# Three products of a two-block transformer kernel: when their last operands are made and their last sums leave the banks

## The edit

Two parts. First, the weight ring of the output product is allocated before the softmax attention, on the other side of SBUF. In the attention's block SyncE loads all four slabs of the first column half, ScalarE makes the high parts of three (in turns 6 to 8) and GpSimd their low parts; the square of each attention output piece is taken by ScalarE in the turn after it is copied out (`accum_out`), with a wait for its own result, so that the square of the whole and its sum are gone from the output phase. Second, in "wo" and "down" the last two items of the second column half are run together by token tiles: all 12 matmuls of tile 0, then of tile 1 and so on, and VectorE adds a tile and norms it while TensorE is at the next. Since both slabs are then held to the end, the split of the slab after next is moved behind the norm (its high part behind the second of the eight copies of the turned rows).

```diff
-    def on_vector(self, dve, chain, use):
+    def on_vector(self, dve, chain, use, front=None):
         for j in range(self.tiles + 1):
             if j < self.tiles:
                 t = self.order[j]
+                if front:
+                    front(t)
...
+        ring, out_ss = life["ring"], life["out_ss"]
+        @block.sync
+        def _(sp):
+            for n in range(SLOTS):
+                ring.load(sp, n, n, weight_slab(io["w_out"], first_slab(n), 0))
+        @block.gpsimd
+        def _(pool):
+            ring.open_raw(pool)
+            for n in range(SLOTS - 1):
+                ring.take_lo(pool, n, n)
...
-            for r in range(len(turns) + 3):
-                if r >= 3:
+            for r in range(len(turns) + 5):
+                if r >= 5:
+                    hd, t = turns[r - 5]
+                    act.wait_ge(o_taken, r - 4)
+                    act.activation(sq[:, 0, :], mix[:, t, hd * DA_V:(hd + 1) * DA_V], ACT.Square,
+                                   accum_out=out_ss[:, t * DA_HEADS + hd:t * DA_HEADS + hd + 1]).then_inc(own_squared, 1)
+                    act.wait_ge(own_squared, r - 4)
+                if 6 <= r < 6 + SLOTS - 1:
+                    ring.round_hi(act, r - 6, r - 6, 0)
+                if 3 <= r < len(turns) + 3:
...
         def _(act):
             turn.on_scalar(act, first)
-            act.activation(sq[:, :, :].rearrange("p (t h) v -> p t h v", t=NT),
-                           mix[:, :, :].rearrange("p t (h v) -> p t h v", h=DA_HEADS), ACT.Square)\
-                .then_inc(squared, 1)
-            gemm.on_scalar(act, blocks[0], 0, slice(0, 1))
             act.wait_ge(mean, 1)
             act.activation(root[:, :], ss[:, :], ACT.Sqrt).then_inc(rooted, 1)
-            gemm.on_scalar(act, blocks[0], 0, slice(1, SLOTS - 1))
             turn.on_scalar(act, second)
...
-            dve.wait_ge(squared, 1)
-            chain(dve.tensor_reduce(ss[:, :], sq[:, :, :], AX.X, ALU.add))
-            dve.tensor_scalar(ss[:, :], ss[:, :], 1.0 / DA_V, EPS, ALU.mult, ALU.add).then_inc(mean, 1)
...
+                    if n == 2 * per - 2:
+                        return
+                    if n == 2 * per - 1:
+                        pe.wait_ge(S["m_lo" if kind == "wo" else "a_lo"], SLAB * per)
+                        for t in range(NT):
+                            rows_t = slice(t * P, (t + 1) * P)
+                            for j in (i - 1, i):
+                                for kk in range(SLAB):
+                                    ...
+                                    last = split_products(pe, bank[:, banks[t], :], ...)
+                                if t == NT - 1:
+                                    last.then_inc(S["item_done"], 1)
+                            if t < NT - 1:
+                                last.then_inc(S["rows_ended"], 1)
+                        return
...
                 if (kind, n) == ("wo", 7):
-                    norm_2.on_scalar(act, lambda e, t: e.wait_ge(S["h_done"], t + 1))
+                    norm_2.on_scalar(act, lambda e, t: e.wait_ge(S["h_done"], t + 1),
+                                     after_1=lambda: split_hi(act, at["wo", 7] + 2))
...
+            def add_last(i, t):
+                if t < NT - 1:
+                    dve.wait_ge(S["rows_ended"], (NT - 1) * (items[i][0] == "down") + t + 1)
+                else:
+                    dve.wait_ge(S["item_done"], i + 1)
+                add_row(i, 1, t)
+                dve.wait_ge(S["dve_taken"], plan.count[i] - NT + t + 1)
+                dve.sem_inc(S["h_done"], 1)
...
                 if (kind, n) == ("wo", 7):
-                    add_rows(i, 1)
-                    norm_2.on_vector(dve, chain)
+                    norm_2.on_vector(dve, chain, front=lambda t: add_last(at["wo", 7], t))
+                    lower(dve, i + 2)
...
-            add_rows(N - 1, 1)
             dve.wait_ge(S["row_landed"], 16)
             last_stats.on_vector(dve, chain, lambda t: dve.scalar_tensor_tensor(
                 h[:, t, :], h[:, t, :], last_stats.rstd[:, t:t + 1], final_row[:, :], ALU.mult, ALU.mult)
-                .then_inc(S["out_done"], 1))
+                .then_inc(S["out_done"], 1), lambda t: add_last(N - 1, t))
```

More of the change, by code:

```diff
@@ L418, in on_scalar, with on_vector @@
                 after_1()
-    def on_vector(self, dve, chain, between=None):
+    def on_vector(self, dve, chain, between=None, front=None):
         def scale(t):
@@ L425, in scale @@
                 .then_inc(self.scaled, 1)
-        self.stats.on_vector(dve, chain, scale)
+        self.stats.on_vector(dve, chain, scale, front)
         if between:
@@ L949, in _, with first_slab @@
             chain(dve.tensor_scalar(lam[:, 0:1], lam[:, 0:1], -LAM_INIT, None, ALU.add))
+def first_slab(i):
+    return (i + KD // 2 // SLAB) % (KD // SLAB)
 def phase_diff_attention(nc, bank, const, io, life):
@@ L972, in phase_diff_attention @@
         o_done, o_taken = s.sem("o_done"), s.sem("o_taken")
-        vec = s.sem("vector_steps")
+        vec, own_squared = s.sem("vector_steps"), s.sem("own_squared")
         ident = const[:, CONSTS["ident"][0]:CONSTS["ident"][1]]
@@ L1025, in columns @@
                 last.then_inc(turned, 1)
+            ring.open_slots(pe)
             for hd in range(DA_HEADS):
@@ L1178, in phase_mix_out @@
     SEMAPHORES.clear()
+    SEMAPHORES.extend(life["ring_sems"])
     with ExitStack() as ctx:
@@ L1183, in phase_mix_out @@
         x_in = s.sb("x_in", [P, NT, D])
-        ring = WeightRing(s)
+        ring = life["ring"]
         gemm = Gemm(s, ring, bank)
@@ L1187, in phase_mix_out @@
         norm_w = s.sb("norm_w", [P, DA_V])
[L1188 to L1191, removed]
+        ss, root = life["out_ss"], s.sb("root", [P, NT * DA_HEADS])
+        w_landed, mean, rooted, weighed, vec = (
+            s.sem("norm_w_landed"), s.sem("mean"), s.sem("rooted"), s.sem("weighed"),
             s.sem("vector_steps"))
@@ L1203, in part @@
         def part(c0):
-            return dict(kind="rows", slab=lambda i, _: weight_slab(io["w_out"], (i + HALF_K // SLAB) % (KD // SLAB), c0),
+            return dict(kind="rows", slab=lambda i, _: weight_slab(io["w_out"], first_slab(i), c0),
                         width=BANK, ktiles=KD, x=lambda kt, m: (xh[:, kt, m * P:(m + 1) * P], xl[:, kt, m * P:(m + 1) * P]),
@@ L1214, in _ @@
             for n, b in enumerate(blocks):
-                gemm.on_sync(sp, b)
+                if n:
+                    gemm.on_sync(sp, b)
                 if n == 0:
@@ L1220, in _ @@
         def _(pool):
-            ring.open_raw(pool)
-            for b in blocks:
-                gemm.on_gpsimd(pool, b)
+            gemm.on_gpsimd(pool, blocks[0], 0, REST)
+            gemm.on_gpsimd(pool, blocks[1])
             nc.clear_and_free_semaphores(dead)
@@ L1241, in _ @@
         def _(pe):
-            ring.open_slots(pe)
             turn.on_tensor(pe, first)
@@ L1261, in _ @@
             gemm.open_banks(dve)
+            dve.tensor_scalar(ss[:, :], ss[:, :], 1.0 / DA_V, EPS, ALU.mult, ALU.add).then_inc(mean, 1)
             turn.on_vector(dve, first)
-            dve.wait_ge(squared, 1)
-            chain(dve.tensor_reduce(ss[:, :], sq[:, :, :], AX.X, ALU.add))
-            dve.tensor_scalar(ss[:, :], ss[:, :], 1.0 / DA_V, EPS, ALU.mult, ALU.add).then_inc(mean, 1)
             dve.wait_ge(w_landed, 16)
@@ L2018, in phase_second @@
                  "mixed_hi", "mixed_lo", "conv_hi", "conv_lo", "gate_used", "summed_c", "m_hi", "m_lo", "back_landed",
-                 "row_landed", "h_done", "hidden", "a_hi", "a_lo", "out_done", "out_stored")
+                 "row_landed", "rows_ended", "h_done", "hidden", "a_hi", "a_lo", "out_done", "out_stored")
         S = {n: s.sem(n) for n in names}
@@ L2276, in on_scalar @@
                 if i + 2 < N:
-                    split_hi(act, i + 2)
+                    if i != at["wo", 7]:
+                        split_hi(act, i + 2)
                 for k in index_units(i):
@@ L2326, in across @@
                     per = 4 if kind == "wo" else KF // 2
+                    if n == 2 * per - 2:
[6 more added lines that the diff above has]
+                                for kk in range(SLAB):
+                                    kt = SLAB * (per - 1 - i + j) + kk
+                                    c = slice(kk * BANK, (kk + 1) * BANK)
+                                    last = split_products(pe, bank[:, banks[t], :],
+                                                          (lh[:, kt, rows_t], ll[:, kt, rows_t]),
+                                                          (wh[:, j % RING, c], wl[:, j % RING, c]), False,
+                                                          kt == SLAB * per - 1)
+                                if t == NT - 1:
[3 more added lines that the diff above has]
+                        return
                     for kk in range(SLAB):
@@ L2609, in finish_m, with add_row, add_first @@
```

(24 more changed lines are left out.)

## What the kernel has to compute

```python
# first block
da = diff_attention(dq, dk, dv, lam, pos)                     # softmax attention, 4 heads of 128 value columns
da = (rmsnorm(da, da_subln_w) * (1.0 - lam_init)).reshape(B, T, DA_WIDTH)
go = gla_bidirectional(...)                                   # linear attention
go = rmsnorm(go, gla_norm_w).reshape(B, T, GLA_WIDTH) * jax.nn.silu(gr)
h = h + jnp.concatenate([da, go], axis=-1) @ w_out            # the output product
h = h + peer_ffn(rmsnorm(h, ln2_w), ...)
# second block (the sparse layer)
m = g0 * y_a + g1 * y_b + g2 * y_c
h = h + m @ w_o                                               # "wo", 1024 x 1024
hn = rms_norm(h, norm2_g)
gate, up = jnp.split(hn @ w_gate_up, 2, axis=-1)
h = h + (jax.nn.silu(gate) * up) @ w_down                     # "down"
return rms_norm(h, final_g)
```

## Baseline

| | |
|---|---|
| median of 3 runs | 2697.26 us (2697.06 to 2698.86) |
| profiled execution: its own time, its span | 2702.41 us, 2700.6 us |
| busy share: PE, PEld, DVE, ACT, POOL | 97%, 79%, 57%, 34%, 37% |
| mean granted TensorE clock, whole span | 0.983 |
| 230 to 300 us (softmax attention): PE, DVE, ACT, POOL busy | 64.2, 47.2, 34.2, 0.0 us of 70.0; granted clock 0.83 |
| 300 to 324 us | 20.0, 13.8, 8.1, 0.0 us of 24.0; granted clock 0.78 |
| 324 to 345 us (start of the output product) | 14.6, 15.6, 8.6, 7.3 us of 21.0; granted clock 0.76 |
| 2312 to 2330 us (from wo to the next product) | 11.3, 11.4, 11.7, 0.0 us of 18.0; granted clock 0.81 |
| low part of a slab of w_out on POOL (L198), x8 | 2394 ns each |
| high part of a slab on ACT (L192), x8 | 1060 ns each |
| first transposes of the output phase (L1153), x16 | 323.68 to 327.33 us |
| last copy of their low part (L1164), x4 | begins 327.99, takes 0.69 us |
| weighing of a 128x128 piece on DVE in the attention (L1094) | 0.34 us |
| scale of a norm's tile, 128x1024, on DVE after wo (L424) | 0.75 us |

### Profiler output for the unedited kernel

How to read it: one execution, slowest core, us unless ns; L and a number is a source line. 1 busy time by engine, 2 the same in 40 slices (tenths; PEclk the granted TensorE clock), 3 DMA queues, 4 the chain that set the end, 5 groups by cost and what they waited for, 6 DMA issues and landing times.

```text
span 2700.6 us, 33589 instructions
## 1 busy us (share of the span) xinstructions
PE 2618.1 (97%) x12573; PEld 2129.8 (79%) x12573; DVE 1549.3 (57%) x3294; ACT 927.8 (34%) x1439; POOL 1008.7 (37%) x615
## 2 busy tenths in 40 slices
PE   8999889999999999999999999999999999999997
PEld 7776678888888888888888888877977777788886
DVE  4235746999688522226888888844974445433322
ACT  4223433333344322223333333443234532322222
POOL 4220020389888888505777777110240000000000
PEclk9998899999999999999999999999999999999999
DMA  5200136755557766659999999732322133233331
GB/s 159 71 25 1 65 108 215 242 125 144 137 129 192 195 148 141 151 175 314 361 359 360 356 359 363 263 105 72 86 80 54 40 86 125 78 98 97 99 96 63
DMA packets 330946, 427.86 MB, mean 158 GB/s; under 512 B 58721, under 2 KB 246913, under 8 KB 330273
## 3 DMA queue, kind: packets, MB, share of 16 engines
q1 hardware_dynamic: 271392, 358.39, 41.3%
q0 software_dynamic: 59392, 67.34, 10.2%
HBM read 362.59 MB, written 63.05 MB: 158 GB/s over the span
## 4 chain that ended last, share of the span: by engine, by line
PE 80%; DVE 3%; ACT 2%; issue 1%; ACTq 0%; DVEq 0%
PE bank L208 25%; PE bank L211 25%; PE bank L212 25%; DVE s_wl L2484 1%; PE bank L1650 1%; PE bank L2422 1%; PE bank L1633 1%; PE bank L2397 0%; PE bank L2380 0%; PE bank L2420 0%; ACT s_wh L2166 0%; PE bank L460 0%; DVE s_score L2535 0%; DVE s_best L2531 0%; ACT L2182 0%
## 5 line engine op out<-in xcount | busy, mean ns | idle before, releaser
L1689 DVE TENSOR_TENSOR pe_wl<-pe_raw,pe_wh 128x1024 fp32r<-128x1024 f32 x272 | 353.9, 1303 | 381.6 <-ACT pe_wh L1549 381.3
L1479 POOL DMA_INDIRECT scratch_sums<-pe_pick,pe_cell_u x256 | 429.8, 1679 | 78.4 <-issue 78.1
L208 PE MATMUL bank<-pe_xh,pe_wh 128*128 128x512 f32 x1152 | 453.4, 394 | 1.3 <-DVE pe_xl L437 1.3
L212 PE MATMUL bank<-pe_xh,pe_wl 128*128 128x512 f32 x1152 | 448.8, 390 | 0.0
L211 PE MATMUL bank<-pe_xl,pe_wh 128*128 128x512 f32 x1152 | 448.6, 389 | 0.0
L1549 ACT ACTIVATE pe_wh<-pe_raw 128x1024 fp32r<-128x1024 f32 x272 | 288.2, 1059 | 323.9 <-PE bank L212 323.9
L2484 DVE TENSOR_TENSOR s_wl<-s_raw,s_wh 128x1024 fp32r<-128x1024 f32 x143 | 193.0, 1351 | 285.9 <-ACT s_wh L2166 284.5
L211 PE MATMUL bank<-pe_wl,pe_hh 128*128 128x512 f32 x768 | 303.9, 396 | 0.0
L212 PE MATMUL bank<-pe_wh,pe_hl 128*128 128x512 f32 x768 | 303.8, 396 | 0.0
L208 PE MATMUL bank<-pe_wh,pe_hh 128*128 128x512 f32 x768 | 303.8, 396 | 0.0
L208 PEld LDWEIGHTS bank<-pe_xh,pe_wh 128*128 128x128 f32 x1152 | 216.4, 188 | 45.9 <-issue 1.2
(11 more groups left out here) (450 smaller groups left out, 4664.4 us busy)
## 6 DMA issues: line engine op xcount, KB each, us to landing
pe_raw<-in_peer_u SPq DMA_DIRECT2D x128, 512.0 KB, 4.1
pe_raw<-in_peer_v SPq DMA_DIRECT2D x128, 512.0 KB, 6.2
scratch_hidden<-pe_a_out SPq DMA_DIRECT2D x128, 256.0 KB, 2.2
pe_a_in<-scratch_hidden SPq DMA_DIRECT2D x128, 192.0 KB, 5.5
s_raw<-in_w_in SPq DMA_DIRECT2D x48, 512.0 KB, 3.8
s_raw<-in_w_gate_up SPq DMA_DIRECT2D x44, 512.0 KB, 4.0
scratch_sums<-pp_zeros SPq DMA_DIRECT2D x16, 1024.0 KB, 6.5
pe_added_gate<-scratch_sums SPq DMA_DIRECT2D x32, 512.0 KB, 8.7
```

The lines of the kernel that those rows point to most:

```text
L208: first = pe.matmul(out, lhs[0], rhs[0], start=start, stop=False, skip_group_check=skip)
L212: return pe.matmul(out, lhs[1], rhs[0], start=False, stop=stop, skip_group_check=skip)
L1479: pool.indirect_dma_start(cells, bass.IndirectOffsetOnAxis(ap=cell_u[:, t, at:at + 1], axis=0), pick[:, t, 2, at:at + 1], None, compute_op ...
L1689: dve.tensor_tensor(wl[:, i % RING, :], raw[:, i % RAW, :], wh[:, i % RING, :].bitcast(F32), ALU.subtract).then_inc(S["w_lo"], 1)
```

## On the chip

Change in run time: -0.27%.

The changed kernel takes 2691.97 us (median of 14 runs, 2685.53 to 2694.87) against 2697.16 us before (14 runs). The ratio is 0.9973, 95% interval 0.9965 to 0.9981, so by the ratio 7.3 us less (5.1 to 9.4) where 14.3 had been forecast; the two medians are 5.2 us apart. The median lies above the forecast range, which ended at 2689 us. The profiled execution took 2686.47 us at a span of 2684.4 us; it is 5.5 us faster than the median, and the profiled execution of before was 5.3 us slower than its own, so the 16.2 us between the two spans overstate the change. The times of the changed kernel also spread more: 4 of 14 lie near 2686 us, the others from 2690.8 to 2694.9 us, and the mean granted clock falls with them, from 0.989 to 0.983.

The account below looks back on a forecast made before the run. The prediction took TensorE to bound the kernel. Net gains at the output product's start with the attention's price, after wo and at the end, 4.5 + 4.3 + 5.5 = 14.3 us, gave 2683 us, range 2677 to 2689.

Parts of the forecast that it names:

- The output product's start: Start of the output product: TensorE's idle 6.42 us for the first low part goes, low clock behind shrinks; 7.5 us gained.
- The price in the attention: In the attention: added squares, three high parts and three low parts, mostly hidden, charged at 3 us; net gain 4.5 us.
- ScalarE's gaps of 1.30 us: In the attention: ScalarE's idle gaps were to hide most of the added work.
- VectorE's slower rate beside GpSimd: Weighing beside GpSimd's splits takes 0.53 us a piece, 0.34 with GpSimd idle; VectorE nearly full in the attention's turns.
- The squares beside the turns: In each attention turn: a square of about half a microsecond, part of the 3 us charged.
- The gap behind wo: From wo's end to the next product: shorter TensorE stop and postponed split, net 4.3 us gained.
- TensorE's stop: After wo: 12.8 us falls to 7 us, transposes starting about 0.9 us after the end and fed throughout.
- the postponed split: After wo: the split of the next slab, moved later, gives back 1.5 us of the gain.
- The tail: From 2686.73 to the span's end: 13.9 us falls to 8.4 us, net 5.5 us gained.
- the 0.8 us for an add of the last tile: At the end: the last tile's add, 0.8 us, first of the steps that make up the remaining 8.4 us.

## Looking back

### Why the prediction was half right

That the kernel gets faster was right; the size was not: 2691.97 us instead of 2683 us. The main cause: the weight splits that the change puts into the softmax attention make it longer, by about as much as the output product gains from them. With the change to the attention and the output product alone the kernel took 2699.11 us against 2696.83 us, ratio 1.0004 (0.9995 to 1.0013), where 4.5 us less had been forecast.

- The output product's start was forecast to gain 7.5 us by the wait of 6.42 us and the low clock behind it. From its first transpose to its last matmul the phase went from 60.3 us to 50.0, 50.9 and 51.3 us in three profiles: 9.0 to 10.3 us. This term was right, even a little small.
- The price in the attention was set at 3 us: this is the step that failed. It was taken as work that hides in ScalarE's gaps of 1.30 us, plus VectorE's slower rate beside GpSimd, averaged over the weighing in the output phase (0.53 us a piece against 0.34), on a VectorE called nearly full, which was busy for 80% of the six turns below (20.01 of 24.90 us). Six of the attention's 16 turns, the ones from its fifth to its eleventh, took 24.9 us before and 28.8, 31.9, 34.2 and 34.3 us in four profiles of kernels that make the splits there. Over a whole execution the price is about 10 us, an estimate: with these changes alone the output product was 9.0 us shorter in the profile and the kernel 1.1 us slower by the ratio. Two things were missed. GpSimd's low part does not slow VectorE's instructions evenly but holds one up nearly to its own end: a scaling of 0.49 us took 2.07 us, a weighing of 0.34 us took 1.82 us, and these are steps on the loop, with an exponential waiting for them. And each delay was counted once at its own length, where in this loop the granted clock falls behind it: in those six turns from 1.00 to between 0.94 and 0.70, and TensorE, busy for 97% of those turns before, ran its matmuls in part of them at the lower level, 1.2 GHz and not 2.4.
- The first of these two could be read from the trace of before. The average of 0.53 us hides two kinds of pieces: by the minimum, median and maximum below (in ns), most took 0.34 us and one took 2.48 us, as long as each of the two low parts that GpSimd made meanwhile, and within each of these two VectorE ran only two pieces. Beside the first low part a step on 128x16 numbers took 1.61 us, which takes 0.17 us in the changed kernel, and ended at 333.72, with GpSimd's 333.69.

```profile
L1274 DVE SCALAR_TENSOR_TENSOR b1m_mix<-b1m_mix,mo_root,mo_norm_w x16: 336/338/2476, 334.4 to 342.6; 128x128 f32<-128x128 f32 x16
```

```profile
331.35 2.34 POOL L198 TENSOR_TENSOR mo_w_lo<-mo_w_raw,mo_w_hi 128x1024 fp32r<-128x1024 f32 x1 [129.85 <-ACT mo_w_hi L192]
332.11 1.61 DVE L1265 TENSOR_SCALAR mo_ss<-mo_ss 128x16 f32<-128x16 f32 x1
```

- That the splits are the cause is shown by moving them. With low parts and high parts moved to the start of the output phase the six turns took 24.9 us again at a granted clock of 1.00, the output product kept its gain (50.8 us), and the kernel took 2687.35 us (5 executions) against 2693.58 us (11) for the change on the same chip; with only the low parts moved it took 2688.00 us, and the six turns 29.1 us.
- The squares beside the turns were charged as part of the 3 us. In the six turns they cost nothing: from one combination of a head's softmaxes to the second after it are 8.29 us at full clock with them and 8.30 us before.
- The gap behind wo was forecast 4.3 us shorter net. From wo's first matmul to down's it is 297.3 us before and 293.3 us after: 4.0 us (4.8 and 4.9 us in two other profiles with the change). The sum is right, and in part by luck. TensorE's stop was to shrink from 12.8 to 7 us and shrank to 8.5, since VectorE added the last tile late here too and the transposes began 2.5 us behind the last matmul, not 0.9. Wo itself, 0.8 us shorter, made up for part of that, but it is as short (43.4 us) with the old order of its matmuls in another profile; and the postponed split gave back 1.1 us where 1.5 had been charged.
- The tail was forecast at 8.4 us behind the last matmuls, 5.5 us less. It shrank by 3.1 us, from 14.8 to 11.7 us (counted from the start of the last high by high matmul). The step that failed is the 0.8 us for an add of the last tile that would start at once: it came about 3 us late. VectorE already took the third tile 2.2 us late, after a wait of 1.36 us for a square root behind a table load of 1.28 us, and the last round of 3.45 us (add, wait of 1.27 us for the square, scaling of the tile before), longer than TensorE's 2.75 us, added the rest. With ScalarE taking a tile's root before it squares the next the tail is 8.1 us, the gap behind wo another 2.4 us shorter, and the kernel takes 2685.89 us against 2693.58 us.
- The two misses, about 4.5 us and 2.4 us, add up to the 7 us between the 14.3 us forecast and the 7.3 us measured by the ratio. That they fit so well is partly luck. The changes to wo and down alone made their stages 7.0 to 7.9 us shorter, depending on which profile without them is the measure, but brought 4.5 us in the median (ratio 0.9982, 0.9973 to 0.9991). And with the splits moved out of the attention the kernel is 8.8 us faster than before in the median, where its output product alone is 9.5 us shorter and wo and the tail another 7.
- Open is where the rest goes. The attention's turns before and behind those six have a shorter and a longer length whatever the kernel (26.4 to 26.5 us or 29.1 to 29.2, and 27.8 to 27.9 us or 30.9 to 32.1), at different granted clocks, and the changed kernel's two profiles show both. The profiled execution of before had the longer one in both places and was 5.3 us slower than its median. So it may be that the changed kernels meet the longer lengths more often; no usual execution of before was profiled, and one or two profiles of each of the others don't show it.

The holding up of VectorE agrees with a rule of the Trainium skill, page "SBUF — State Buffer", section "SBUF: two separate sides": a GpSimd instruction and a VectorE instruction that has two SBUF inputs, or runs in a two-port mode, exclude each other on a shared pair of ports for a whole instruction, and the loser waits. The trace agrees: the scaling and the weighing that began within GpSimd's 2.35 and 2.48 us ended 0.29 and 0.14 us behind it, while a maximum (L1138, from PSUM) that began at 276.01, within the same GpSimd instruction, took its usual 0.70 us. The Trainium skill's page "TensorE: Matmul & The Clock Gate", section "What's actually happening", says that a gate sets TensorE's clock by how busy it has been of late. By that rule the trace agrees, with 0.94 to 0.70 in the six turns that the splits thin out. In the slower of the changed kernel's two profiled executions it fell without any wait of TensorE longer than 0.9 us.

### What to carry to other kernels

Work put beside a loop that keeps several engines close to full is priced by which instruction it meets, not by busy shares: where two engines slow each other, look at the shortest and the longest of the instructions and not at their average (0.34 and 2.48 us here, where the average said 0.53), and charge a step that may be held up with up to its partner's length, plus what TensorE's clock does behind it. If the work can start with the next stage and still be ready with that stage's own first steps (here the first matmul came 3.1 us behind the first transpose, whether the low part of 2.4 us was made in the attention or beside the transposes, and 3.6 us with the high part moved too), put it there and leave only the loads in the loop. When sums are taken tile by tile, compare the taker's round, its waits included, with the producer's, above all in the round in which a function's table is loaded: one round of 4.88 us with a table load in it and one of 3.45 us, against 2.75 us of TensorE, made the last tile's add about 3 us late.

### What was not expected of the hardware

- The changed kernel has executions 11 us apart on one chip (2685.62 to 2696.86 us), and the mean granted clock orders them: 0.989 at the fastest, 0.982 at the slowest. Its two profiles differ by as much in the attention alone (83.2 and 94.4 us), with the same instructions: 2.7 us of it before any split is made, 5.4 us beside the splits, 3.1 us behind them.
- About a microsecond of delay on ScalarE, with no GpSimd work beside it, was followed by some 10 us at the lower clock (from about 272 to 283 us of the kernel whose low parts were made in the output phase), and no wait of TensorE of over 0.9 us stood before it.
